# Scoring two short row blocks in the unused part of another block's PSUM banks

## The chip, the cores and the metric

The kernel runs on one core of one Trainium2 chip. The metric is the device time of one execution in microseconds. The core has a matrix engine (PE, with its weight loads shown apart as PEld), a vector engine (DVE), a scalar engine (ACT), a general engine (POOL) and SyncE (SP). Each of them runs its own list of instructions strictly in the order in which the program wrote it, and they wait for each other by semaphores.

## The reference

The reference is one layer of a decoder with two kinds of attention heads that share one input projection. All arithmetic is 32-bit floating point.

```python
def stick_breaking(q, k, v, q_pos, bias):
    z = einsum('bqhd,bshd->bhqs', q, k) * HEAD_DIM ** -0.5 + bias
    mask = s_pos[None, :] < q_pos[:, None]
    log_keep = where(mask, log_sigmoid(-z), 0.0)
    log_remain = cumsum(log_keep shifted by one, reverse=True)
    a = where(mask, exp(log_sigmoid(z) + log_remain), 0.0)
    return einsum('bhqs,bshd->bqhd', a, v)

def prompt_layer(x, ...):
    q_sb, k_sb, v_sb, g_sb, q_dl, k_dl, v_dl, g_dl = in_projection(rmsnorm(x), w_in)
    o_sb = stick_breaking_prompt(q_sb, k_sb, v_sb, sb_b)
    res = [dilated_prompt(q_dl, k_dl, v_dl, slopes, w, r) for (w, r) in ((128, 1), (512, 4), (2048, 16))]
    o_dl = combine_by_denominator(res)
    return x + rmsnorm(concat(gate * headnorm(o_sb), gate * headnorm(o_dl)) @ w_out), k, v, ...
```

The prompt has 1024 positions of width 1024. There are 8 stick-breaking heads and 8 dilated heads with 64 columns each. The three dilated windows are computed as one masked softmax with a table that is added to the scores. A smaller part, the same layer for 8 sequences of 8 new tokens with cached keys, runs at the end and is not touched by the change.

## The kernel before, in words

**Phases.** The heads are taken in pairs, since two heads of 64 columns fill the 128 rows of the matrix engine. There are four pairs of stick-breaking heads ("sb") and four of dilated heads ("dl"), taken in turn: sb 0, dl 0, sb 1, dl 1 and so on. That makes eight phases. Phases 1 to 6 follow the same plan ("main"), phase 7 a second ("late") and phase 8 a third ("last").

**Slots.** A phase has 40 slots (`NS`). The program of each engine is written by a function `attention()` that goes through the slots and writes what belongs to each. Attention itself is made of 20 steps (`STEPS`); step k is turned by PE in slot 2k (`turn_rows`, L808, written T0 to T19 in this text; it transposes pieces of finished rows) and multiplied with V in slot 2k + 2 (`values`, L828 and L829). Between the turn and the values ACT and DVE split the turned piece in two parts (`low_part` is DVE's, L1436).

**Rows.** The 1024 query positions are 8 blocks n = 0 to 7 of 128 rows. Because of the causal mask block n has 128 (n + 1) key columns. `PAIRS` is the order in which blocks are scored: 6, 7, 5, 4, 3, 2, 1, 0. A "row (h, n)" is block n of head h of the pair. A block is scored in pieces of up to 512 columns, since a PSUM bank holds 512 columns. Piece (n, c) is columns 512 c and up of block n, so blocks 4 to 7 have two pieces. One piece is one score visit of PE (`score`, L793): for each of the two heads three matmuls, head h into `sc_bank[:, h]`. Before a visit PE waits for `copied`, which DVE raises when it has copied the piece before out of the banks (`copy_scores`, L1459 and L1461 in an sb phase, L1467 in a dl phase).

**From a row's score to its turn.** For an sb row: DVE copies the scores; one slot later ACT takes exponential and logarithm (`soften`, L1125 and L1127); two slots after the copy DVE sums backwards (`running_sum`, L1482, a scan); three slots after it POOL subtracts (`difference`, L1721); four slots after it ACT takes the exponential (`probability`, L1132). Then PE may turn the row. For a dl row: copy with table and minimum, exponential on ACT (L1119), reciprocal and scaling on DVE (L1486, L1488). Step T8, in slot 16, is the first that needs row (0, 4).

**Banks and slots.** `PIECE_SLOT` gives each piece its slot. Negative slots lie in the phase before: blocks 6 and 7 of the next phase are scored in slots 25 to 34.

**Projection.** The input projection for the next phase is cut into units of three matmuls (L711 to L713). `shares()` lays the units over the slots so that the planned cost of all slots is even; `slot_cost()` charges a score visit three times its columns plus 300. When a group of units ends, ACT and DVE take it out of its bank, and POOL splits the next weights into a high part (L1695, a CAST) and a low part (L1697), one half `h` at a time: half 0 one slot after the group's end, half 1 two slots after.

**Names.** `sc_bank`, `proj_bank` and `o_bank` are PSUM; `work` holds the rows, `sums` the scans' buffers, `split` the parts of a turned piece, `small` single columns of statistics.

Of the kernel before, what the change touches and what calls it, by code (L numbers as in the profile page):

```python
# [40 lines left out]
LINEAR = 40.0  # L41
# [46 lines left out]
NBIG, NSMALL = len(BIG), len(SMALL)  # L88


PAIRS = (6, 7, 5, 4, 3, 2, 1, 0)
ROWS = [(h, n) for n in PAIRS for h in range(2)]
PIECES = [(n, c) for n in PAIRS for c in range(n // 4 + 1)]
NPIECES = 2 * len(PIECES)
STEPS = [(h, g, c) for g in (3, 2, 1, 0) for h in range(2) for c in range(g + 1)]
NROWS, NSTEPS = len(ROWS), len(STEPS)
# [20 lines left out]

NS = 2 * NSTEPS
HIGH_AT = {14 + 2 * e: e for e in range(8)}
PIECE_SLOT = [-15, -12, -9, -6, 2, 5, 8, 11, 14, 17, 20, 22]  # L120
LEAD_FROM = NS + PIECE_SLOT[0]
ROW_SLOT = [PIECE_SLOT[PIECES.index((n, n // 4))] + 2 * h for h, n in ROWS]


def pieces_at(s):
# [31 lines left out]
def slot_cost(s, first):  # L157

    cost = 0
    for _, p in pieces_at(s):  # L160
        cost += 3 * piece_columns(p) + 300
    if not first:
        if s % 2 == 0:
            cost += 260 * (step_columns(s // 2) // P)
        if s >= 2 and (s % 2 == 0 or s == NS - 1):
            cost += 2 * step_columns(s // 2 - 1)
    return cost
# [59 lines left out]
def before(x, n):  # L227

    return isinstance(x, int) and x < n


def hymba_step(nc, x_prompt, x_sample, cache_k_sb, cache_v_sb, cache_k_dil, cache_v_dil, page_table,
# [4 lines left out]
    with stack:  # L237
        main = ExitStack()

        def sb(name, shape, dt=F32, ctx=stack):  # L240
            return ctx.enter_context(nc.sbuf_tensor(name, shape, dt))
# [11 lines left out]
        eps_c = sb("eps_c", [P, 1])  # L253
        one_c = sb("one_c", [P, 1])
        pages = sb("pages", [1, 16], I32)
        small = sb("small", [P, 24])

        h_hi = sb("h_hi", [P, NK, TOK], F32R, main)
        h_lo = sb("h_lo", [P, NK, TOK], F32R, main)
# [19 lines left out]
        mask_t = sb("mask_t", [P, P], F32, main)  # L279
# [4 lines left out]
        tables = sb("tables", [P, 2, SEQ], F32, main)  # L284
# [42 lines left out]
        proj_bank, sc_bank, o_bank = ps  # L327
# [28 lines left out]
        scored = sem("scored")  # L356
# [330 lines left out]
        def _(pe):  # L687
# [92 lines left out]
            def score(kind, i, p):  # L780

                a, br = phase_of(kind, i) - 1, 0 if kind == "sb" else 1
                n, c = PIECES[p]
                if p == 0:
                    pe.wait_ge(big_free, NBIG * a + 6)
                if not (before(a, 1) and p == 0):
                    pe.wait_ge(copied, NPIECES * a + 2 * p)
                cols = piece_columns(p)
                qq, kk = slice(P * n, P * n + P), slice(512 * c, 512 * c + cols)
                for h in range(2):  # L790
                    for x, (q, k) in enumerate(((q_hi, k_hi), (q_hi, k_lo), (q_lo, k_hi))):
                        rows = slice(HD * h, HD * h + HD)
                        last = mm(sc_bank[:, h, 0:cols], q[br][rows, qq], k[br][rows, kk], start=(x == 0), stop=(x == 2))  # L793
                        if x == 2:
                            last.then_inc(scored, 1)

# [202 lines left out]
        def _(act):  # L999
# [113 lines left out]
            def soften(kind, i, r):  # L1113

                row, n = row_tile(r), P * (ROWS[r][1] + 1)
                h, m = ROWS[r]
                act.wait_ge(copied, NPIECES * (phase_of(kind, i) - 1) + 2 * PIECES.index((m, m // 4)) + h + 1)
                if kind == "dl":
                    av(row, row, ACT.Exp, scale=-1.0, bias=small[:, 4 + r % 4:5 + r % 4],  # L1119
                       accum_out=small[:, 8 + r % 4:9 + r % 4]).then_inc(dl_exp, 1)  # L1120
                    return
                tmp = sums[:, r % 2, 0:n]
                if not (before(i, 1) and r < 2):
                    act.wait_ge(sb_diff, NROWS * i + r - 1)
# [180 lines left out]
        def _(dve):  # L1305
            ve = nc.vector
# [132 lines left out]
            def copy_scores(kind, i, p):  # L1439

                n, c = PIECES[p]
                a, cols, final = phase_of(kind, i) - 1, piece_columns(p), c == n // 4
                if kind == "sb" and p == 0:
                    ve.tensor_copy(small[:, 20:22], bias_all[:, bass.ds(i * 2, 2)]).then_inc(bias_set, 1)
                    dve.wait_ge(bias_set, i + 1)
                if kind == "dl" and p == 0:
                    for h in range(2):
                        dve.wait_ge(table_in[h], 16 * i + 16)
                for h in range(2):
                    r = ROWS.index((h, n))  # L1450
                    when, step = FREE_AT[h, n]
                    if c == 0 and not (before(a, 1) and when < 0):
                        dve.wait_ge(turned, NSTEPS * (a + when) + step)
                    dve.wait_ge(scored, NPIECES * a + 2 * p + h + 1)
                    row = row_tile(r)[:, 512 * c:512 * c + cols]
                    if kind == "sb":
                        b, past = small[:, 20 + h:21 + h], cols - P if final else cols
                        if past:
                            ins = ve.tensor_scalar(row[:, 0:past], sc_bank[:, h, 0:past], b, LINEAR, ALU.add, ALU.min)  # L1459
                        if final:  # L1460
                            ins = ve.scalar_tensor_tensor(row[:, past:cols], sc_bank[:, h, past:cols], b, mask_t[:], ALU.add, ALU.min)  # L1461
                        ins.then_inc(copied, 1)
# [13 lines left out]

            def running_sum(kind, i, r):
# [371 lines left out]
```

## Time and profile before

| what | value |
|---|---|
| median of three runs | 880.16 us (879.92 to 882.42) |
| the profiled execution's own time | 880.76 us |
| its span in the trace | 879.0 us |
| PE busy | 814.6 us, 93% |
| DVE busy | 568.7 us, 65% |
| ACT busy | 471.3 us, 54% |
| POOL busy | 307.6 us, 35% |

The profiled execution took 0.60 us longer than the median, and 1.76 us of it lie outside the span. A share of 93% is a mean over a start (about 60 us), eight phases (about 85 to 710 us) and an end. A busy PE need not be at its peak: ends of matmuls are modelled, so in the tables below the distance from one start to the next says how long a matmul took. Where a row has a bracket, the engine stood idle before it for the time in the bracket, and the name behind the arrow is what it waited for.

### The profile page before, as it was taken

The page shows a single profiled execution, that of the slowest core. Times are in us where ns is not written, and L with a number is a line of the kernel's source. Part 1 is how long each engine was busy: PE and PEld are TensorE (multiplying, and loading weights), DVE is VectorE, ACT ScalarE, POOL GpSimd, SP SyncE. Part 2 cuts the span into 40 slices and gives each one's busy share as a digit, 9 for nine tenths or more (in the row PEclk, how much of TensorE's full clock was granted, in tenths as well). Part 3 has the DMA queues.
Part 4 walks back from the last instruction along what each step waited for, and adds up shares of the span by engine and source line. Part 5 has one row for each costly group of instructions (what it writes and reads, how often), then busy time and mean ns, then how long its engine had stood idle before and what let it go on. Part 6 is the DMA issues. An engine that isn't in the chain of part 4 may idle for free.

```text
span 879.0 us, 16551 instructions
## 1 busy us (share of the span) xinstructions
PE 814.6 (93%) x5544; PEld 715.1 (81%) x5544; DVE 568.7 (65%) x1164; ACT 471.3 (54%) x918; POOL 307.6 (35%) x254
## 2 busy tenths in 40 slices
PE   3999999999989999996999999989979669999997
PEld 2888889999878998996889989878968556777775
DVE  5747787676678776766687776768676953323433
ACT  6516665543666655455566544566664843444432
POOL 2225554121445422315364221444600750232321
PEclk9999999999999999999999999999999779999999
DMA  8131222123311222221221212312114934767711
GB/s 284 43 104 50 43 60 78 41 50 93 102 34 46 78 66 44 81 89 58 44 81 47 76 45 79 107 40 48 51 54 118 307 118 131 215 201 230 228 72 50
DMA packets 140249, 83.15 MB, mean 95 GB/s; under 512 B 44418, under 2 KB 134274, under 8 KB 139906
## 3 DMA queue, kind: packets, MB, share of 16 engines
q1 hardware_dynamic: 138498, 69.46, 27.8%
q10 hardware_dynamic: 1664, 12.58, 4.1%
q8 instruction: 47, 0.77, 0.4%
q14 instruction: 40, 0.33, 0.1%
HBM read 64.98 MB, written 25.43 MB: 103 GB/s over the span
## 4 chain that ended last, share of the span: by engine, by line
PE 71%; issue 12%; DVE 7%; ACT 6%; POOL 3%; DMA 1%; SPq 0%; DVEq 0%; POOLq 0%; ACTq 0%
PE proj_bank L711 12%; PE proj_bank L713 11%; PE proj_bank L712 11%; PE sc_bank L933 10%; PE sc_bank L793 6%; PE sc_bank L808 5%; PE o_bank L828 3%; PE o_bank L829 3%; PE proj_bank L835 2%; PE sc_bank L743 2%; PE o_bank L890 2%; POOL w_hi L1695 1%; DVE split L1436 1%; PE sc_bank L982 1%; DVE work L1482 1%
## 5 line engine op out<-in xcount | busy, mean ns | idle before, releaser
L711 PE MATMUL proj_bank<-h_hi,w_hi 128*128 128x384 f32 (+1 forms) x768 | 279.1, 363 | 0.0
L713 PE MATMUL proj_bank<-h_hi,w_lo 128*128 128x384 f32 (+1 forms) x768 | 253.2, 330 | 0.0
L712 PE MATMUL proj_bank<-h_lo,w_hi 128*128 128x384 f32 (+1 forms) x768 | 252.6, 329 | 0.0
L1436 DVE TENSOR_TENSOR split<-sc_bank,split 128x512 fp32r<-128x512 f32 (+1 forms) x160 | 101.3, 633 | 114.9 <-ACT split L1111 111.4
L711 PEld LDWEIGHTS proj_bank<-h_hi,w_hi 128*128 128x128 f32 x768 | 146.3, 190 | 19.9 <-issue 15.9
L1721 POOL TENSOR_TENSOR work<-work 128x896 f32<-128x896 f32 (+7 forms) x64 | 94.8, 1486 | 182.1 <-DVE work L1482 182.1
L712 PEld LDWEIGHTS proj_bank<-h_lo,w_hi 128*128 128x128 f32 x768 | 146.7, 191 | 3.4 <-issue 3.4
L713 PEld LDWEIGHTS proj_bank<-h_hi,w_lo 128*128 128x128 f32 x768 | 145.7, 190 | 0.0
L1111 ACT ACTIVATE split<-sc_bank 128x512 fp32r<-128x512 f32 (+1 forms) x160 | 87.7, 549 | 100.7 <-PE sc_bank L808 100.0
L1695 POOL CAST w_hi<-w_raw 128x512 fp32r<-128x512 f32 x64 | 50.5, 788 | 162.7 <-PE proj_bank L713 133.4
L828 PE MATMUL o_bank<-split,v_st 128*128 128x256 f32 x320 | 86.3, 291 | 20.9 <-DVE split L1436 20.4
L808 PE MATMUL sc_bank<-consts,work 128*128 128x128 f32 x576 | 92.9, 280 | 12.1 <-ACT work L1132 5.9
L1482 DVE TENSOR_TENSOR_SCAN work<-work 128x896 f32<-128x896 f32 (+7 forms) x64 | 91.7, 1443 | 8.9 <-ACT work L1127 8.9
L808 PEld LDWEIGHTS sc_bank<-consts,work 128*128 128x128 f32 x576 | 72.7, 144 | 19.6 <-ACT work L1132 7.3
L1697 POOL TENSOR_TENSOR w_lo<-w_raw,w_hi 128x512 fp32r<-128x512 f32 x64 | 86.6, 1353 | 5.1
L828 PEld LDWEIGHTS o_bank<-split,v_st 128*128 128x128 f32 x320 | 61.7, 193 | 31.2 <-DVE split L1436 25.7
L829 PE MATMUL o_bank<-split,v_st 128*128 128x256 f32 x320 | 80.3, 284 | 0.0
L1125 ACT ACTIVATE work<-work 128x896 f32<-128x896 f32 (+7 forms) x64 | 43.7, 683 | 41.7 <-POOL work L1721 24.2
L829 PEld LDWEIGHTS o_bank<-split,v_st 128*128 128x128 f32 x320 | 62.0, 194 | 0.5 <-issue 0.5
L1119 ACT ACTIVATE work<-work,small 128x896 f32<-128x896 f32 (+7 forms) x64 | 49.4, 772 | 22.0 <-DVE small L1474 17.9
L933 PE MATMUL sc_bank<-wo_hi,y_lo 128*128 128x512 f32 x128 | 52.4, 410 | 0.0
L933 PE MATMUL sc_bank<-wo_hi,y_hi 128*128 128x512 f32 x128 | 52.4, 409 | 0.0
(151 smaller groups left out, 1329.7 us busy)
## 6 DMA issues: line engine op xcount, KB each, us to landing
w_raw<-in_w_in_dram SPq DMA_DIRECT2D x64, 256.0 KB, 2.9
work<-in_x_prompt_dram SPq DMA_DIRECT2D x8, 512.0 KB, 8.4
tables<-in_c_prompt_table_dram ACTq DMA_DIRECT2D x8, 512.0 KB, 3.7
out_dram<-in_cache_k_dil_dram ACTq DMA_DIRECT2D x8, 512.0 KB, 4.1
out_dram<-in_cache_v_dil_dram ACTq DMA_DIRECT2D x8, 512.0 KB, 4.0
kc<-in_cache_k_sb_dram SPq DMA_DIRECT2D x64, 64.0 KB, 1.9
vc<-in_cache_v_sb_dram SPq DMA_DIRECT2D x64, 64.0 KB
wo_raw<-in_w_out_dram SPq DMA_DIRECT2D x8, 512.0 KB, 9.9
```

What stands on the lines that cost most here:

```text
L711: mm(o, w_hi[s][:, k, :], h_hi[:, k, c0:c0 + n_all], start=(k == 0), stop=False)
L712: mm(o, w_hi[s][:, k, :], h_lo[:, k, c0:c0 + n_all], start=False, stop=False)
L713: last = mm(o, w_lo[s][:, k, :], h_hi[:, k, c0:c0 + n_all], start=False, stop=(k == NK - 1))
L808: last = mm(bank[:, P * x:P * x + P], work[:, ROW_OFF[h, n] + P * kb:ROW_OFF[h, n] + P * kb + P], ident, start=True, stop=True, is_transpo ...
L828: mm(o, st, a_hi[:, k % 2, at], start=(c == 0 and x == 0), stop=False, skip_group_check=True)
L829: last = mm(o, st, a_lo[:, k % 2, at], start=False, stop=(c == g and x == 1), skip_group_check=True)
L933: last = mm(sc_bank[:, 2 * b + half, :], y[:, b, e, :], w[:, e, 512 * half:512 * half + 512], start=(e == 0 and p == 0), stop=(e == 7 and ...
L1111: av(a_hi[:, k % 2, 0:n], turn_bank(name, ("T", k), odd)[:, 0:n], ACT.Copy).then_inc(high_set, 1)
L1436: ve.tensor_tensor(a_lo[:, k % 2, 0:n], turn_bank(name, ("T", k), odd)[:, 0:n], a_hi[:, k % 2, 0:n].bitcast(F32), ALU.subtract).then_inc(l ...
L1482: ve.tensor_tensor_scan(back, back, back, 0.0, ALU.add, ALU.max).then_inc(sb_sum, 1)
L1697: gp.tensor_tensor(w_lo[t % 2][:, ks, :], w_raw[:, h], w_hi[t % 2][:, ks, :].bitcast(F32), ALU.subtract)\
L1721: gp.tensor_tensor(row_tile(r), row_tile(r), sums[:, r % 2, 0:P * (ROWS[r][1] + 1)], ALU.subtract)\
```

## The change

Four pieces share two visits. Piece (1, 0), 256 columns, is scored right behind piece (5, 1), 256 columns, into the other half of the same two banks; piece (2, 0), 384 columns, right behind piece (4, 1), 128 columns. PE does not wait for `copied` between the two pieces of such a visit, and DVE's copy of the first waits for the scores of both. A phase has ten visits in place of twelve. The order of the rows becomes 6, 7, 5, 1, 4, 2, 3, 0, and the row slots of blocks 1 and 2 lie 3 behind their piece's slot. Block 1 is scored in slot 5 (before: 20), block 2 in slot 11 (17), block 3 in slot 17 (14), block 0 in slot 20 (22). Blocks 6, 7, 5 and 4 keep their slots. The planner no longer charges 300 for the two joined pieces. The minima of dl rows have eight columns in `small` in place of four. The core of the diff:

```diff
-PAIRS = (6, 7, 5, 4, 3, 2, 1, 0)
+PAIRS = (6, 7, 5, 1, 4, 2, 3, 0)
+BESIDE = {(1, 0): (5, 1), (2, 0): (4, 1)}
...
-PIECE_SLOT = [-15, -12, -9, -6, 2, 5, 8, 11, 14, 17, 20, 22]
+PIECE_SLOT = [-15, -12, -9, -6, 2, 5, 5, 8, 11, 11, 17, 20]
-ROW_SLOT = [PIECE_SLOT[PIECES.index((n, n // 4))] + 2 * h for h, n in ROWS]
+ROW_SLOT = [PIECE_SLOT[PIECES.index((n, n // 4))] + 2 * h + (3 if (n, 0) in BESIDE else 0) for h, n in ROWS]
...
+def piece_at(p):
+    at = piece_columns(PIECES.index(BESIDE[PIECES[p]])) if PIECES[p] in BESIDE else 0
+    return slice(at, at + piece_columns(p))
...
-        cost += 3 * piece_columns(p) + 300
+        cost += 3 * piece_columns(p) + (0 if PIECES[p] in BESIDE else 300)
...
-                if not (before(a, 1) and p == 0):
+                if not (before(a, 1) and p == 0) and PIECES[p] not in BESIDE:
                     pe.wait_ge(copied, NPIECES * a + 2 * p)
...
-                        last = mm(sc_bank[:, h, 0:cols], q[br][rows, qq], k[br][rows, kk], start=(x == 0), stop=(x == 2))
+                        last = mm(sc_bank[:, h, piece_at(p)], q[br][rows, qq], k[br][rows, kk], start=(x == 0), stop=(x == 2),
+                                  skip_group_check=True)
...
-                    dve.wait_ge(scored, NPIECES * a + 2 * p + h + 1)
+                    shared = PIECES[p] in BESIDE.values()
+                    dve.wait_ge(scored, NPIECES * a + 2 * (p + shared) + h + 1)
+                    bank = sc_bank[:, h, piece_at(p)]
...
-                    low = small[:, 4 + r % 4:5 + r % 4] if c == 0 else small[:, r % 4:r % 4 + 1]
+                    low = small[:, 24 + r % 8:25 + r % 8] if c == 0 else small[:, r % 4:r % 4 + 1]
```

The order of the other engines follows from the slots. POOL, first phase, from slot 11 on, as it was; the CAST pairs are the two halves of the weight split, and the last row is the difference of row (0, 4):

```order
L1688 ISA
L1690 ISA [waits w_loaded0]
L1695 CAST w_hi<-w_raw 128x512 [waits big_done]
L1696 ISA
L1697 TENSOR_TENSOR w_lo<-w_raw,w_hi 128x512 [waits w_hi_set]
L1695 CAST w_hi<-w_raw 128x512 [waits w_loaded1,big_done]
L1696 REGISTER_ALU
L1697 TENSOR_TENSOR w_lo<-w_raw,w_hi 128x512 [waits w_hi_set]
L1720 REGISTER_ALU
L1721 TENSOR_TENSOR work<-work 128x640 [waits sb_sum]
```

And as it is now:

```order
L1702 ISA [waits w_loaded0]
L1707 CAST w_hi<-w_raw 128x512 [waits big_done]
L1708 ISA
L1709 TENSOR_TENSOR w_lo<-w_raw,w_hi 128x512 [waits w_hi_set]
L1732 REGISTER_ALU
L1733 TENSOR_TENSOR work<-work 128x256 [waits sb_sum]
L1707 CAST w_hi<-w_raw 128x512 [waits w_loaded1,big_done]
L1708 REGISTER_ALU
L1709 TENSOR_TENSOR w_lo<-w_raw,w_hi 128x512 [waits w_hi_set]
L1732 REGISTER_ALU
L1733 TENSOR_TENSOR work<-work 128x640 [waits sb_sum]
```

Both differences of block 1 (128x256) have come in ahead of the difference of row (0, 4): the first, not in these rows, stands ahead of the first half of the weight split, the second is now between the two halves, so that the second half stands between it and the difference of row (0, 4).

DVE in the same place as it was, from the end of taking the third K group out of its bank (L1341) by the copies of piece (4, 1) and the low part of a step to the scan of row (0, 4):

```order
L1341 STREAM_TRANSPOSE stage<-proj_bank 128x320 [waits stage_out0]
L1454 REGISTER_ALU
L1461 SCALAR_TENSOR_TENSOR work<-sc_bank,small,mask_t 128x128 [waits scored]
L1454 REGISTER_ALU
L1461 SCALAR_TENSOR_TENSOR work<-sc_bank,small,mask_t 128x128 [waits scored]
L1435 REGISTER_ALU
L1436 TENSOR_TENSOR split<-sc_bank,split 128x512 [waits high_set]
L1480 REGISTER_ALU
L1482 SCALAR_TENSOR_TENSOR work<-work 128x640 [waits sb_ln]
```

And as it is now (line numbers are 10 to 12 higher in the changed file):

```order
L1343 REGISTER_ALU [waits big_done]
L1345 TENSOR_TENSOR k_lo<-proj_bank,k_hi 128x256 [waits hi_set]
L1347 ISA
L1347 COPY samp<-proj_bank 128x64
L1350 REGISTER_ALU
L1351 STREAM_TRANSPOSE stage<-proj_bank 128x320 [waits stage_out0]
L1445 REGISTER_ALU
L1446 TENSOR_TENSOR split<-sc_bank,split 128x512 [waits high_set]
L1492 REGISTER_ALU
L1494 SCALAR_TENSOR_TENSOR work<-work 128x256 [waits sb_ln]
L1492 REGISTER_ALU
L1494 SCALAR_TENSOR_TENSOR work<-work 128x640 [waits sb_ln]
```

A scan of row (1, 1), 256 columns, is now ahead of the scan of row (0, 4). The copies of (4, 1) moved ahead of the K group, and the copies of (2, 0), which stood far behind, are between them and the K group.

## Rows read from the trace of the kernel before

**Rows 1.** Page, first part: busy us (share of the span), instructions.
```profile
PE 814.6 (93%) x5544; PEld 715.1 (81%) x5544; DVE 568.7 (65%) x1164; ACT 471.3 (54%) x918; POOL 307.6 (35%) x254
```

**Rows 2.** Waits of PE: engine, tile, line, releaser: us in total, times, longest.
```profile
PE sc_bank L808 <- ACT work L1132: 5.9, 7, 1.2
```

**Rows 3.** Timeline of PE, two visits: start, us, engine, line, operation, shapes, count.
```profile
174.55 0.28 PE L828 MATMUL o_bank<-split,v_st 128*128 128x256 f32 x1
174.67 0.28 PE L829 MATMUL o_bank<-split,v_st 128*128 128x256 f32 x1
174.88 0.39 PE L793 MATMUL sc_bank<-k_hi,q_hi 64*128 64x256 f32 x2
...
175.43 0.44 PE L711 MATMUL proj_bank<-h_hi,w_hi 128*128 128x384 f32 x1
175.71 0.34 PE L712 MATMUL proj_bank<-h_lo,w_hi 128*128 128x384 f32 x1
175.89 0.34 PE L713 MATMUL proj_bank<-h_hi,w_lo 128*128 128x384 f32 x1
...
181.34 0.50 PE L793 MATMUL sc_bank<-k_hi,q_hi 64*128 64x512 f32 x2
...
182.24 0.39 PE L828 MATMUL o_bank<-split,v_st 128*128 128x256 f32 x1
```

**Rows 4.** Timeline of PE at T8 of phase 3; idle time before it in the bracket.
```profile
281.32 0.44 PE L808 MATMUL sc_bank<-consts,work 128*128 128x128 f32 x2 [1.18 <-ACT work L1132]
```

**Rows 5.** Timeline of DVE in phase 3, ahead of the scan of row (0, 4).
```profile
270.78 0.69 DVE L1436 TENSOR_TENSOR split<-sc_bank,split 128x512 fp32r<-128x512 f32 x1 [1.23 <-ACT split L1111]
...
273.90 0.56 DVE L1461 SCALAR_TENSOR_TENSOR work<-sc_bank,small,mask_t 128x128 f32<-128x128 f32 x2
274.39 0.68 DVE L1436 TENSOR_TENSOR split<-sc_bank,split 128x512 fp32r<-128x512 f32 x1
275.88 1.63 DVE L1482 TENSOR_TENSOR_SCAN work<-work 128x640 f32<-128x640 f32 x1 [0.81 <-ACT work L1127]
```

**Rows 6.** Timeline of POOL in phase 3, weight split and difference of row (0, 4).
```profile
271.41 1.13 POOL L1695 CAST w_hi<-w_raw 128x512 fp32r<-128x512 f32 x1
...
274.18 0.61 POOL L1695 CAST w_hi<-w_raw 128x512 fp32r<-128x512 f32 x1
274.87 1.29 POOL L1697 TENSOR_TENSOR w_lo<-w_raw,w_hi 128x512 fp32r<-128x512 f32 x1
277.59 1.57 POOL L1721 TENSOR_TENSOR work<-work 128x640 f32<-128x640 f32 x1 [1.43 <-DVE work L1482]
```

**Rows 7.** Lines by shape, DVE, phases 1 to 7: count, busy us, mean ns, idle before.
```profile
L1459 DVE TENSOR_SCALAR work<-sc_bank,small 128x256 f32<-128x256 f32 x14 | 6.6, 470 | 0.0
...
L1482 DVE TENSOR_TENSOR_SCAN work<-work 128x256 f32<-128x256 f32 x8 | 6.3, 782 | 0.0
```

**Rows 8.** The same of POOL.
```profile
L1721 POOL TENSOR_TENSOR work<-work 128x256 f32<-128x256 f32 x8 | 6.0, 752 | 15.7 <-DVE work L1482 15.7
```

**Rows 9.** Timeline of PE, waits at the ends of phases 2 and 6.
```profile
247.61 0.39 PE L828 MATMUL o_bank<-split,v_st 128*128 128x256 f32 x1 [2.39 <-DVE split L1436]
...
580.44 0.39 PE L828 MATMUL o_bank<-split,v_st 128*128 128x256 f32 x1 [2.33 <-DVE split L1436]
```

**Rows 10.** Windows behind those waits: stretch, PE, PEld, DVE, ACT, POOL busy, PE clock.
```profile
247.70:250.00 2.30, 2.06 (x14) 1.93 (x15) 2.30 (x2) 0.69 (x1) 0.16 (x1) 1.00 0.00 0
581.30:584.50 3.20, 3.16 (x12) 3.16 (x12) 2.53 (x5) 1.04 (x3) 1.84 (x1) 0.50 0.00 0
```

**Rows 11.** Window of phase 8, DVE alone: length, busy (instructions), PE clock, DMA share.
```profile
684.40:702.30 17.90, 17.42 (x43) 0.77 0.94 318
```

**Rows 12.** PE behind that window.
```profile
707.19 0.58 PE L828 MATMUL o_bank<-split,v_st 128*128 128x256 f32 x1 [5.10 <-DVE split L1436]
```

**Rows 13.** Lines by shape, DVE, in that window.
```profile
L1488 DVE TENSOR_SCALAR work<-work,small 128x256 f32<-128x256 f32 x2 | 1.8, 892 | 0.1
...
L1467 DVE CUSTOM_DVE_ANT_0 work<-sc_bank,tables 128x384 f32<-128x384 f32 x2 | 1.0, 546 | 0.0
```

More of the change, by code:

```diff
@@ L255, in hymba_step @@
         pages = sb("pages", [1, 16], I32)
-        small = sb("small", [P, 24])
+        small = sb("small", [P, 32])
         h_hi = sb("h_hi", [P, NK, TOK], F32R, main)
@@ L1118, in soften @@
                 if kind == "dl":
-                    av(row, row, ACT.Exp, scale=-1.0, bias=small[:, 4 + r % 4:5 + r % 4],
+                    av(row, row, ACT.Exp, scale=-1.0, bias=small[:, 24 + r % 8:25 + r % 8],
                        accum_out=small[:, 8 + r % 4:9 + r % 4]).then_inc(dl_exp, 1)
@@ L1458, in copy_scores @@
                         if past:
-                            ins = ve.tensor_scalar(row[:, 0:past], sc_bank[:, h, 0:past], b, LINEAR, ALU.add, ALU.min)
+                            ins = ve.tensor_scalar(row[:, 0:past], bank[:, 0:past], b, LINEAR, ALU.add, ALU.min)
                         if final:
-                            ins = ve.scalar_tensor_tensor(row[:, past:cols], sc_bank[:, h, past:cols], b, mask_t[:], ALU.add, ALU.min)
+                            ins = ve.scalar_tensor_tensor(row[:, past:cols], bank[:, past:cols], b, mask_t[:], ALU.add, ALU.min)
                         ins.then_inc(copied, 1)
@@ L1464, in copy_scores @@
                     hold(dve, "dve")
-                    low = small[:, 4 + r % 4:5 + r % 4] if c == 0 else small[:, r % 4:r % 4 + 1]
+                    low = small[:, 24 + r % 8:25 + r % 8] if c == 0 else small[:, r % 4:r % 4 + 1]
                     at = 1024 - P * (n + 1) + 512 * c
-                    ins = ve.tensor_tensor_reduce(out=row, in0=sc_bank[:, h, 0:cols], in1=tables[:, h, at:at + cols],
+                    ins = ve.tensor_tensor_reduce(out=row, in0=bank, in1=tables[:, h, at:at + cols],
                                                   scale=1.0, scalar=3.0 * FAR, op0=ALU.add, op1=ALU.min, accum_out=low)
@@ L1472, in copy_scores @@
                         r = ROWS.index((h, n))
-                        dve.wait_ge(row_min, 8 * i + r + 1)
-                        ve.tensor_tensor(small[:, 4 + r % 4:5 + r % 4], small[:, 4 + r % 4:5 + r % 4], small[:, r % 4:r % 4 + 1], ALU.min)\
+                        dve.wait_ge(row_min, 8 * i + 2 * [m for m in PAIRS if m > 3].index(n) + h + 1)
+                        ve.tensor_tensor(small[:, 24 + r % 8:25 + r % 8], small[:, 24 + r % 8:25 + r % 8], small[:, r % 4:r % 4 + 1], ALU.min)\
                             .then_inc(copied, 1)
```

## The prediction

> **What bounds the kernel now.** I read the page's first part, then PE's waits, then the timelines of PE, DVE and POOL around the longest of these waits, and last the windows of phase 8. PE is busy for 93% of the span [rows 1], so the reader is to see that in most stretches time is won by giving PE less to do, and lost by letting it wait. In the list of PE's waits one line belongs to the rows this change moves: seven waits, 5.9 us, for the last exponential of an sb row [rows 2]. The timeline shows one of them at T8 of phase 3: PE is ready, and row (0, 4) comes 1.18 us later [rows 4]. So in sb phases T8 is set by the chain of row (0, 4) on DVE, POOL and ACT and not by PE: whatever is put into that chain moves T8 by its full length, and whatever is taken from PE ahead of T8 only makes the wait longer. In dl phases I found no wait there. Phase 8 is another case: over 17.90 us DVE is busy for 17.42 [rows 11], and right behind it PE waits 5.10 us [rows 12]; there DVE is the bound.
>
> **What two visits less save on PE.** A visit of 256 columns lasts 0.55 us from its first start to the next line's (175.43 - 174.88), one of 512 columns 0.90 (182.24 - 181.34) [rows 3]. Both rows say x2: the two heads start together. Two visits of 256 columns joined are the matmuls of one of 512: 2 x 0.55 - 0.90 = 0.20 saved. Each visit also costs at its ends: the entry takes 0.21 (174.88 - 174.67) where the step before took 0.12, and the first projection matmul behind it 0.28 (175.71 - 175.43) where the next took 0.18. That is 0.09 + 0.10 more. Sum: 0.39 a visit; 128 beside 384 columns also gives 512, and I take it at the same price. Two visits a phase: 0.8 us. If a joined visit should not run like one of 512 columns, the least is the two ends, 0.4 a phase.
>
> **Where that counts.** In dl phases 2, 4 and 6 nothing of the changed rows is waited for, so PE passes it on: 3 x 0.8 = -2.4. In sb phases, ahead of T8 the two joined visits add 0.90 - 0.55 and about as much again (0.4), and the visit of block 3 (384 columns, 0.90 at most, with its ends) goes behind it: ahead of T8 PE has about 0.2 less, which the wait eats, and 0.6 less behind T8, which is kept.
>
> **The chain of row (0, 4) in an sb phase: DVE.** In phase 3 DVE ran from the low part at 270.78, which itself waited for ACT, to the scan of row (0, 4) at 275.88 with 0.81 of idle time before the scan [rows 5]. Between the same two points now stand in addition the scan of (0, 1), 0.78, the scan of (1, 1), 0.78 [rows 7], and the copies of (2, 0): two of 256 columns at 0.47 [rows 7] and two masked ones of 128 that together took 0.56 [rows 5], 1.5. That is 3.06; the idle 0.81 takes some of it, and 2.25 are left at most. So the scan of (1, 1) ends between 277.4 (if DVE loses only 1.5: starts of neighbours lie nearer than their durations) and 278.1.
>
> **POOL.** Before, both halves of the weight split were done by 276.16 (274.87 + 1.29), and POOL then waited 1.43 for the scan of (0, 4) [rows 6]. Now the difference of (1, 1), 0.75 [rows 8], is ahead of the second half, and that half ahead of the difference of (0, 4). From 277.4 to 278.1: + 0.75, + CAST 0.61 and low part 1.29 [rows 6], that is 280.05 to 280.75; + 1.57 for the difference of (0, 4) [rows 6], 281.6 to 282.3; from the end of that difference to T8 it took 2.16 (281.32 - 279.16), so T8 starts at 283.8 to 284.5 in place of 281.32: 2.5 to 3.2 later. Were POOL not in the way, DVE alone would give 1.5 to 2.25, and if the slack hid everything, nothing. I take 2.5: the copies' means come from stretches where they stand beside other work, and I have counted no gap as usable but the one before the scan. Queued behind T8 are PE's own projection units and values: all wait with it. Per sb phase +2.5 - 0.6 = +1.9, four times +7.6. The other differences move up; none was late before, so I put them at nothing.
>
> **The clock after the longer wait.** T8's wait would be 1.18 + 2.5 + 0.2, nearly 4 us. Behind the wait of 2.39 us at 247.61 [rows 9] the granted clock was 1.00, 2.4 GHz; behind that of 2.33 at 580.44 it was 0.50, 1.2 GHz, for 3.2 us [rows 10], which is 1.6 us of work lost. A wait of nearly 4 us is longer than both, so I let the clock fall behind three of the four: +4.8. Bounds: 0 and four times, 6.4.
>
> **Phase 8.** What DVE does for blocks 1 and 2 there goes to earlier slots, ahead of the full stretch: copies of (2, 0), 1.0, those of (1, 0), less than that, and the two scalings of block 1, 1.8 [rows 13], up to 3.8 in all. Some 1.0 of it will land inside the stretch again, since it begins soon after: -2.8, between 0 and -3.8.
>
> **Copies and the wider `small`.** The number of copies, scans and exponentials is the same; DVE's copy of (5, 1) waits for three matmuls more a head, some 0.35 us, covered by the visit's long way ahead of its chain. If that cover were missing, row (1, 5) would be 0.35 later, and nothing waits for it before T8.
>
> **Sum.** -2.4 + 7.6 + 4.8 - 2.8 = +7.2 on the profiled execution's 880.76, that is 887.96; it took 0.60 more than the median, so 887.4, which I set at 887.3.
>
> **A rule weighed.** The CAST at 271.41 took 1.13 us beside vector instructions with two inputs in SBUF; the one at 274.18 took 0.61 [rows 6] beside a low part that reads one input from PSUM [rows 5]. The Trainium skill (SBUF — State Buffer, "Who interferes with whom") says that a DVE instruction with two SBUF inputs contends with a GpSimd instruction that reads SBUF, and that one holds the shared ports while the other is blocked; these two rows agree. By it the second half of the split, which now falls beside the scan of (0, 4), would start only when that scan has ended, and T8 would be later still; the next paragraph's first case prices that from rows.
>
> **Rivals.**
> A. POOL is held up by the scan. The split's second half would begin at 277.4 + 0.75 and finds the scan of (0, 4), 1.63 [rows 5], under way; the longer CAST row, 1.13 in place of 0.61, is the least that this adds. T8 +3.4 (2.5 + 0.5, and DVE at its longer end by 0.4), and the clock falls behind all four: 4 x (3.4 - 0.6) + 6.4 - 2.4 - 2.8 = +12.4, 892.5. For it: the CAST rows. Against: most splits are not beside a scan.
> B. T8 does not get later, and the time is faster. The place is DVE and POOL between slots 10 and 14: DVE is 65% busy, POOL 35% [rows 1], and if copies and scans of block 1 find idle time that I have not seen, the chain of (0, 4) keeps its time. Then each phase keeps at least 0.6: -2.4 - 2.4 - 2.8 = -7.6, 872.5. The turn from faster to slower lies where T8 is about 1.9 us later without a fall of the clock (4 x 1.3 = 5.2). Against: DVE's rows leave 0.81 only.
> C. Only DVE is late, by 1.5 less what ACT's earlier ending gives back, say 1.2, and the clock holds: 4 x 0.6 - 5.2 = -2.8, 877.3. For it: POOL's split may run while DVE is still copying.
> D. T8 is later by about 2 and the clock falls once or not at all: within 0.3% of 880.16.
> E. The joined visits give only their ends, 0.4: +1.2 in dl and +1.6 in sb phases on the forecast, 890.
>
> **How the numbers follow.** The forecast has 0.42, A 0.12, B 0.17, C 0.13, D 0.11, E 0.05. A measurement of this kernel can tell about 0.3%, 2.6 us, from no change. Faster is B and C, 0.30; same is D, 0.11; slower is the forecast, A and E, 0.59. The range reaches from B's 872 to A's 893, since both signs hold much of the chance. The forecast's own range is 883 (two falls of the clock fewer, 3.2, and phase 8 at -3.8) to 890 (T8 later by 3.2, 4 x 0.7 more).
>
> **What would show it.** In the profile after, each step is read from one place. Joined visits: a score visit of 0.90 us with six matmuls a head and no wait between. T8: the wait of PE for the exponential in phases 1, 3, 5 and 7 should be 3 to 4.5 us and not about 1. DVE: the scan of row (0, 4) 1.5 to 2.3 us further from the low part of T5. POOL: a CAST between the two differences of 256 and 640 columns. Clock: stretches of 0.50 behind T8. Phase 8: PE's wait of 5.10 us shrinks by 2 to 3. The prediction is wrong if T8's wait stays near 1 us, then case B holds; or if it grows and the clock stays at 1.00, then C or D.

## The result and the profile after

The changed kernel takes 901.73 us (median of four runs, 900.46 to 902.26) against 880.18 us for the kernel before: a ratio of 1.0237 with a 95% interval of 1.0217 to 1.0257. It is slower, as forecast, but by three times as much: the prediction said 887.3, at most 893. The profiled execution took 901.46 us, its span is 899.7.

PE's busy time hardly moved (page, first part; it answers to [rows 1]):

```profile
PE 818.2 (91%) x5544; PEld 721.7 (80%) x5544; DVE 570.5 (63%) x1164; ACT 471.7 (52%) x918; POOL 310.2 (34%) x254
```

PE's waits (the columns are those of [rows 2]) grew by 16.0 us in the line for the last exponential of an sb row, from 5.9 to 21.9:

```profile
PE sc_bank L818 <- ACT work L1142: 21.9, 7, 5.3
```

To see where time went, the reader takes the start of T0 of each phase from PE's timeline (L818 in this file) and compares the distances from one phase to the next:

| stretch | before us | after us | change |
|---|---|---|---|
| phases 1, 3, 5, 7 (sb) | 80.2, 80.4, 82.6, 76.1 | 86.1, 87.9, 86.7, 81.4 | +5.9, +7.5, +4.1, +5.3 |
| phases 2, 4, 6 (dl) | 83.2, 86.6, 83.2 | 82.4, 85.8, 82.4 | -0.8, -0.8, -0.8 |
| phase 8 and the end | 221.5 | 222.4 | +0.9 |
| ahead of phase 1 | 85.1 | 84.6 | -0.5 |

The sum, before rounding, is +20.7. Inside the sb phases (phases 1, 3, 5, 7 in this order) the change is +4.0, +4.1, +4.0, +4.1 from T7 to T8; +2.2, +2.5, +1.1, +3.4 from T8 to T9; -0.2, -0.3, -0.2, -0.8 from T9 to the next phase; and -0.1, +1.2, -0.8, -1.4 from T0 to T7, where the clock of the phase's first microseconds differs from one execution to the next.

**T8 of phase 3.** PE's row answers to [rows 4]: the wait is 4.97 us in place of 1.18.

```profile
291.15 0.48 PE L818 MATMUL sc_bank<-consts,work 128*128 128x128 f32 x1 [4.97 <-ACT work L1142]
```

T7 starts at 276.0 in the kernel before and at 281.7 here, so rows are compared 5.7 us apart. DVE, answering to [rows 5]; the scan of (0, 4) is the row with 640 columns:

```profile
276.99 0.69 DVE L1446 TENSOR_TENSOR split<-sc_bank,split 128x512 fp32r<-128x512 f32 x1 [1.60 <-ACT split L1121]
277.60 0.68 DVE L1494 TENSOR_TENSOR_SCAN work<-work 128x256 f32<-128x256 f32 x1
...
279.94 0.60 DVE L1473 SCALAR_TENSOR_TENSOR work<-sc_bank,small,mask_t 128x128 f32<-128x128 f32 x2
280.46 0.47 DVE L1471 TENSOR_SCALAR work<-sc_bank,small 128x256 f32<-128x256 f32 x1
280.85 0.34 DVE L1473 SCALAR_TENSOR_TENSOR work<-sc_bank,small,mask_t 128x128 f32<-128x128 f32 x1
...
282.65 0.65 DVE L1446 TENSOR_TENSOR split<-sc_bank,split 128x512 fp32r<-128x512 f32 x1
...
283.82 1.46 DVE L1494 TENSOR_TENSOR_SCAN work<-work 128x640 f32<-128x640 f32 x1
```

The low part at 276.99 is the one of [rows 5] (1.23 and 1.60 of waiting for ACT before them); counted from T7 it comes 0.47 later than there. Behind it come the scan of (0, 1), the copies of (4, 1), those of (2, 0), and at 283.23 the scan of (1, 1), with no idle time left; the scan of (0, 4) starts at 283.82, 2.2 later than before. Of this 1.73 lie between the low part and the scan (6.83 in place of 5.10). The 0.47 come from PE's list: the matmuls of the head norm (L752), for which ACT waits ahead of the high part, now start 0.86 ahead of T5 and started 1.30 ahead, since a projection unit no longer stands between.

POOL, answering to [rows 6]:

```profile
283.98 1.84 POOL L1733 TENSOR_TENSOR work<-work 128x256 f32<-128x256 f32 x1 [2.10 <-DVE work L1494]
285.76 0.61 POOL L1707 CAST w_hi<-w_raw 128x512 fp32r<-128x512 f32 x1
286.45 1.26 POOL L1709 TENSOR_TENSOR w_lo<-w_raw,w_hi 128x512 fp32r<-128x512 f32 x1
287.67 1.54 POOL L1733 TENSOR_TENSOR work<-work 128x640 f32<-128x640 f32 x1
```

The difference of (1, 1), 256 columns, takes 1.84 us here, where the mean before was 0.75 [rows 8]; then come the second half of the split and the difference of (0, 4).

**Behind T8.** The windows (columns as in [rows 10]; the last two are the share and the rate of the DMA engines) show PE without work for 4.8 us, then two stretches behind T8:

```profile
286.20:291.00 4.80, 0.00 (x0) 0.00 (x0) 2.64 (x2) 3.62 (x7) 3.29 (x4) 0.94 0.12 18
291.10:294.60 3.50, 3.45 (x14) 3.45 (x14) 1.56 (x2) 1.63 (x3) 1.10 (x2) 0.50 0.26 66
294.60:298.30 3.70, 3.70 (x19) 2.80 (x18) 1.66 (x4) 0.13 (x1) 0.98 (x1) 0.64 0.77 229
```

The clock is at 0.50, 1.2 GHz, for 3.5 us and at a mean of 0.64 in the 3.7 us behind: longer than the 3.2 us of [rows 10]. It fell within the wait, so the first window has a mean of 0.94. Windows laid closer show one low stretch of 6.7 us in phases 1, 3 and 7 (phase 3 in the first row) and a shorter one in phase 5 (second row):

```profile
290.50:297.20 6.70, 6.05 (x22) 5.19 (x23) 2.27 (x5) 2.22 (x4) 2.55 (x2) 0.50 0.56 161
464.60:467.80 3.20, 2.83 (x11) 2.83 (x11) 1.05 (x2) 1.94 (x4) 1.39 (x1) 0.50 0.14 26
```

**A joined visit** on PE, that of (4, 1) and (2, 0), answering to [rows 3]:

```profile
276.08 0.33 PE L802 MATMUL sc_bank<-k_hi,q_hi 64*128 64x128 f32 x2
276.24 0.28 PE L802 MATMUL sc_bank<-k_lo,q_hi 64*128 64x128 f32 x2
276.35 0.28 PE L802 MATMUL sc_bank<-k_hi,q_lo 64*128 64x128 f32 x2
276.46 0.39 PE L802 MATMUL sc_bank<-k_hi,q_hi 64*128 64x384 f32 x2
276.69 0.34 PE L802 MATMUL sc_bank<-k_lo,q_hi 64*128 64x384 f32 x2
276.86 0.34 PE L802 MATMUL sc_bank<-k_hi,q_lo 64*128 64x384 f32 x2
277.13 0.41 PE L720 MATMUL proj_bank<-h_hi,w_hi 128*128 128x320 f32 x1
```

It has six matmuls a head and no wait, and lasts 1.05 us where I put 0.90; the other kind, 256 beside 256 columns, lasts 0.92.

**Phase 8.** PE's wait for the low part of T6 is longer, 3.39 us against 1.26 (before in the first row, after in the second); the wait of 5.10 us [rows 12], which was to shrink by 2 to 3, is 4.87 (third row):

```profile
684.41 0.39 PE L828 MATMUL o_bank<-split,v_st 128*128 128x256 f32 x1 [1.26 <-DVE split L1436]
706.36 0.39 PE L838 MATMUL o_bank<-split,v_st 128*128 128x256 f32 x1 [3.39 <-DVE split L1446]
727.92 0.58 PE L838 MATMUL o_bank<-split,v_st 128*128 128x256 f32 x1 [4.87 <-DVE split L1446]
```

ACT's timeline shows where the longer wait for T6 starts (idle time in the bracket):

```profile
704.14 0.42 ACT L1040 ACTIVATE turn<-turn 128x256 f32<-128x256 f32 x1 [3.80 <-DVE turn L1366]
```

And DVE's what stands ahead there:

```profile
702.66 0.56 DVE L1479 CUSTOM_DVE_ANT_0 work<-sc_bank,tables 128x384 f32<-128x384 f32 x1
703.14 0.08 DVE L1479 DVE_READ_ACCUMULATOR2_ANT small<- 128x1 f32 x1
...
703.62 0.42 DVE L1366 TENSOR_SCALAR turn<-proj_bank 128x256 f32<-128x256 f32 x1
```

ACT's list has the gate's exponential (L1040) ahead of the high part of T6. It waits 3.80 us for DVE's copy of the gate's columns (L1366), and ahead of that DVE now copies (2, 0), 0.56 and 0.55. From T0 to T19 phase 8 takes 1.8 us more than before; the end behind it, which the change does not touch, takes 0.8 less in this execution.

### The profile page after: what moved, and what is told of

Its sections match the earlier page's. It is cut to its first block, busy times and chain, and to the rows that moved or that the text cites. A ratio compares the mean times of both kernels' runs of the same rounds, so it can differ in the third digit from the quotient of the medians.

```text
span 899.7 us, 16539 instructions
## 1 busy us (share of the span) xinstructions
PE 818.2 (91%) x5544; PEld 721.7 (80%) x5544; DVE 570.5 (63%) x1164; ACT 471.7 (52%) x918; POOL 310.2 (34%) x254
## 4 chain that ended last, share of the span: by engine, by line
PE 61%; issue 17%; POOL 8%; DVE 7%; ACT 5%; DMA 1%; SPq 0%; POOLq 0%; DVEq 0%; ACTq 0%
PE proj_bank L720 10%; PE sc_bank L943 10%; PE proj_bank L722 9%; PE proj_bank L721 9%; PE sc_bank L802 5%; PE sc_bank L818 5%; POOL work L1733 4%; PE o_bank L838 3%; PE o_bank L839 2%; POOL w_hi L1707 2%; POOL w_lo L1709 2%; PE proj_bank L845 2%; PE o_bank L900 2%; DVE work L1494 1%; PE sc_bank L992 1%
## 5 line engine op out<-in xcount | busy, mean ns | idle before, releaser
L1733 POOL TENSOR_TENSOR work<-work 128x896 f32<-128x896 f32 (+7 forms) x64 | 101.2, 1584 | 180.3 <-DVE work L1494 180.3
L818 PE MATMUL sc_bank<-consts,work 128*128 128x128 f32 x576 | 95.6, 287 | 28.8 <-ACT work L1142 21.9
L838 PE MATMUL o_bank<-split,v_st 128*128 128x256 f32 x320 | 87.9, 295 | 25.2 <-DVE split L1446 25.0
L818 PEld LDWEIGHTS sc_bank<-consts,work 128*128 128x128 f32 x576 | 74.2, 147 | 40.4 <-ACT work L1142 23.3
L1494 DVE TENSOR_TENSOR_SCAN work<-work 128x896 f32<-128x896 f32 (+7 forms) x64 | 96.7, 1521 | 1.4 <-ACT work L1137 1.4
L838 PEld LDWEIGHTS o_bank<-split,v_st 128*128 128x128 f32 x320 | 63.2, 197 | 36.8 <-DVE split L1446 29.0
L1709 POOL TENSOR_TENSOR w_lo<-w_raw,w_hi 128x512 fp32r<-128x512 f32 x64 | 83.6, 1306 | 5.1
L839 PE MATMUL o_bank<-split,v_st 128*128 128x256 f32 x320 | 82.1, 289 | 0.0
L839 PEld LDWEIGHTS o_bank<-split,v_st 128*128 128x128 f32 x320 | 63.6, 199 | 0.5 <-issue 0.5
L1471 DVE TENSOR_SCALAR work<-sc_bank,small 128x512 f32<-128x512 f32 (+3 forms) x80 | 45.3, 582 | 11.1 <-PE sc_bank L802 10.8
```

The lines of the kernel that those rows point to most:

```text
L818: last = mm(bank[:, P * x:P * x + P], work[:, ROW_OFF[h, n] + P * kb:ROW_OFF[h, n] + P * kb + P], ident, start=True, stop=True, is_transpo ...
L838: mm(o, st, a_hi[:, k % 2, at], start=(c == 0 and x == 0), stop=False, skip_group_check=True)
L839: last = mm(o, st, a_lo[:, k % 2, at], start=False, stop=(c == g and x == 1), skip_group_check=True)
L1494: ve.tensor_tensor_scan(back, back, back, 0.0, ALU.add, ALU.max).then_inc(sb_sum, 1)
L1709: gp.tensor_tensor(w_lo[t % 2][:, ks, :], w_raw[:, h], w_hi[t % 2][:, ks, :].bitcast(F32), ALU.subtract)\
L1733: gp.tensor_tensor(row_tile(r), row_tile(r), sums[:, r % 2, 0:P * (ROWS[r][1] + 1)], ALU.subtract)\
```

## The experiments

All are compared with the kernel before, on the chip on which they ran.

**1. The chain in nearly the old order.** Rows and pieces are taken apart: pieces, visits and copies stay, the chain gets an order of its own.

```diff
-ROWS = [(h, n) for n in PAIRS for h in range(2)]
+CHAIN = (6, 7, 5, 4, 2, 3, 1, 0)
+ROWS = [(h, n) for n in CHAIN for h in range(2)]
-ROW_SLOT = [...]
+ROW_SLOT = [-12, -10, -6, -4, 5, 7, 11, 13, 14, 16, 17, 19, 20, 22, 22, 24]
```

(`small` gets 16 columns each for the dl minima and sums, here and wherever the chain has its own order.)

> The joined visits and their copies stay where the changed kernel has them; only the chain behind the copies (exponential, scan, difference, last exponential) takes the rows in the order 6, 7, 5, 4, 2, 3, 1, 0, so that no scan or difference of block 1 stands ahead of row (0, 4). Theory 1 (the two scans and the two differences of block 1, with the half of the weight split that now stands between, make row (0, 4) late): the copies of (2, 0) alone remain, 1.33 us against 0.81 of idle time, so T8's wait falls from 4.96 to about 2.0 us in phases 1, 3, 5 and 7, and the time to about 877. Rival (the joined visits themselves, their copies or PE's order make T8 late): the wait stays above 3.5 us and the time above 895.

886.63 us, ratio 1.0057 (1.0038 to 1.0075). T8 in phase 3:

```profile
282.77 0.33 PE L819 MATMUL sc_bank<-consts,work 128*128 128x128 f32 x1 [1.72 <-ACT work L1143]
```

The wait is 1.72 in phases 1, 3 and 5 and 1.73 in phase 7, a little under the 2.0 expected, and T8 comes 0.5 later than before in place of 4.1. So the chain's order, not the joined visit, makes T8 late. The time is 10 us above the forecast. About half of that is a new wait at T14, which I had not foreseen:

```profile
307.49 0.33 PE L819 MATMUL sc_bank<-consts,work 128*128 128x128 f32 x1 [0.77 <-DVE split L1447]
```

With the scans of block 3 (512 columns) later than before, POOL's difference of (0, 1) comes behind a weight split; ACT's exponential of (0, 0) waits for it, and behind that in ACT's list stands the high part of T12, and behind the one of (1, 0) that of T13. Against the changed kernel that costs 1.0 to 1.5 us a phase between T9 and T14, 5.2 in all; 3.5 more than before lie in phase 8 and the end.

**2. Copies of (2, 0) three slots later.** As 1, and DVE copies (2, 0) in slot 14: `COPY_SLOT = {(2, 0): 14}`.

> As the run before, and DVE copies piece (2, 0) out of the banks three slots later, behind the scan of row (0, 4). Theory 1: nothing is left ahead of that scan that was not there in the kernel before, T8's wait is 1.2 to 1.4 us, and the visits' saving of 0.7 a phase comes through: 872 to 875. Rival (the joined visits make T8 late): no change against the run before.

883.72 us, ratio 1.003 (1.0012 to 1.0048). T8's wait is 1.47 to 1.51, T8 0.2 to 0.3 later than before: in this order the copies are worth 0.2. The wait at T14 stayed (1.3 a phase), so the time was missed again.

**3. Both halves of the split together.** The changed kernel; POOL's loop does both halves behind the third K group at once:

```diff
-                            split_after(ended[0], group, j, h)
+                            for x in ((0, 1) if h == 0 else ()) if (group, j) == ("K", 2) else (h,):
+                                split_after(ended[0], group, j, x)
```

> The changed kernel, but POOL does both halves of the weight split that follows the third K group one after the other, ahead of the second difference of block 1; nothing else moves. Theory 1 with POOL as its larger half: the split's second half, 0.61 + 1.27 us, leaves the place between the differences of (1, 1) and (0, 4), T8 comes about 1.9 us earlier, wait about 3.1 us, time 890 to 895. Rival (DVE's scans alone set T8): T8's wait stays at 4.9 to 5.0, time 901 to 902.

898.78 us, ratio 1.021 (1.0177 to 1.0243). T8's wait is 4.18 (4.50 in phase 7), and T8 comes 3.3 later than before, so only 0.8 of the 1.9 came back. POOL's timeline in phase 3:

```profile
281.04 0.60 POOL L1707 CAST w_hi<-w_raw 128x512 fp32r<-128x512 f32 x1
281.73 1.29 POOL L1709 TENSOR_TENSOR w_lo<-w_raw,w_hi 128x512 fp32r<-128x512 f32 x1
...
283.64 1.84 POOL L1733 TENSOR_TENSOR work<-work 128x256 f32<-128x256 f32 x1 [0.63 <-DVE work L1494]
```

DVE's scan of (0, 4) in the same kernel:

```profile
283.48 1.46 DVE L1494 TENSOR_TENSOR_SCAN work<-work 128x640 f32<-128x640 f32 x1
```

The split is done by 283.0 and still the difference of (1, 1) cannot go faster: it ends at 285.48, 0.54 behind the end of the scan (283.48 + 1.46 = 284.94). In the changed kernel it ends at 285.82, 0.54 behind 285.28. Both theories of this experiment are wrong in part: the split is in the way, but under it lies the scan.

**4. PE kept busy during the wait.** Ahead of T8 in sb phases:

```diff
+                    if first == 0 and kind == "sb" and s == 16:
+                        pe.wait_ge(copied, NPIECES * (ph - 1) + 2 * PIECES.index((3, 0)))
+                        for x in range(18):
+                            for h in range(2):
+                                rows = slice(HD * h, HD * h + HD)
+                                mm(sc_bank[:, h, :], q_hi[br][rows, 0:P], k_hi[br][rows, 0:512], start=True, stop=True, ...)
```

> The changed kernel with 18 pairs of score matmuls of 512 columns (about 0.24 us a pair) put in front of T8 in the sb phases, into banks whose content is no longer needed; they only give PE work during its wait. Theory 1 says that T8 is set by the chain on DVE, POOL and ACT, so T8 starts at the same distance from slot 14 (9.4 us); if the lower clock behind T8 comes from the wait, the granted clock behind T8 stays 1.00 and 2 to 2.5 us a phase come back: 892 to 894. Rival (the clock falls for what follows T8 and not for the wait): the stretch of 0.50 stays and the time is 901 to 902 or more.

893.48 us, ratio 1.0136 (1.0104 to 1.0168). T8 starts as late as in the changed kernel (4.1 to 4.2 more than before from T7), and behind it the clock stays up:

```profile
289.60:293.10 3.50, 3.50 (x23) 3.02 (x24) 2.04 (x3) 1.63 (x3) 1.57 (x2) 1.00 0.27 66
293.10:296.80 3.70, 3.70 (x29) 3.66 (x28) 3.02 (x7) 2.90 (x6) 0.45 (x1) 1.00 0.78 231
```

From T8 to T9 the four phases take -0.3, -0.3, -0.2 and +0.7 against before, together 9.2 less than the changed kernel. The medians agree, each against the kernel before on its own chip: 12.3 above it in place of 21.55, which is 9.25 less. T8 is as late and the clock stays, so it is PE's idle time in the wait that makes the clock fall; that the filled work is useless does not matter to it.

**5 and 6. One joined visit alone.** `PAIRS = (6, 7, 5, 1, 4, 3, 2, 0)` with `BESIDE = {(1, 0): (5, 1)}`, and `PAIRS = (6, 7, 5, 4, 2, 3, 1, 0)` with `BESIDE = {(2, 0): (4, 1)}`; blocks that are not joined have a visit of their own: in 5 block 3 in slot 14 and block 2 in slot 17 as before, block 0 in slot 20 as in the changed kernel; in 6 block 3 in slot 17 as in the changed kernel, blocks 1 and 0 in slots 20 and 22 as before.

> One part alone: only piece (1, 0) is joined to (5, 1), and block 1 goes through the chain ahead of block 4 as in the changed kernel; block 2 keeps its own visit in slot 17 and its place in the chain. Theory 1 (block 1's scans and differences, with the split between them, are most of what makes row (0, 4) late): T8's wait stays at 4.0 to 4.6 us in phases 1, 3, 5 and 7, time 893 to 898. Rival (the copies of (2, 0) are the larger part): T8's wait falls below 3 us, time below 889.

> The other part alone: only piece (2, 0) is joined to (4, 1); block 1 keeps its own visit in slot 20 and its place in the chain behind block 4. Theory 1: T8's wait is 1.6 to 1.9 us (as in the run with the order 6, 7, 5, 4, 2, 3, 1, 0), time 880 to 885. Rival (the copies of (2, 0) are the larger part): T8's wait above 3 us, time above 890.

Block 1 alone: 896.73 us, ratio 1.0178 (1.0163 to 1.0194); T8's wait is 4.20 to 4.94, T8 comes 3.0 to 4.3 later. Block 2 alone: 881.48 us, ratio 1.0014 (1.0004 to 1.0025); T8's wait is 1.15 to 1.19, below the 1.6 to 1.9 expected, and T8 is not later at all. Its sb phases are still 0.3 to 0.5 longer than before, with a wait of 0.4 to 0.5 at T14 in three of them (0.13 in phase 7).

T8 in phase 3, block 1 alone:

```profile
288.06 0.44 PE L818 MATMUL sc_bank<-consts,work 128*128 128x128 f32 x1 [4.21 <-ACT work L1142]
```

And block 2 alone:

```profile
280.68 0.33 PE L818 MATMUL sc_bank<-consts,work 128*128 128x128 f32 x1 [1.18 <-ACT work L1142]
```

Dl phases are 0.3 to 0.6 shorter in each, about half of the 0.8 with both. Block 1 alone costs 16.1 of the 21.55 us, block 2 alone 0.8. The rest appears only with both: T8 comes 1.0 later with both than with block 1 alone in phases 1, 3 and 5. A likely reason, which no run isolates, is that the copies of (2, 0) alone fit into the idle 0.81 us of [rows 5], and behind block 1's scans no idle time is left.

**7 and 8. The very chain of the kernel before.** As 1 and 2 with `CHAIN = (6, 7, 5, 4, 3, 2, 1, 0)`, the row slots of before, and (3, 0) scored in slot 14 (in 8 in slot 15, with its rows in 15 and 17), (0, 0) in 22.

> Both joined visits and their copies as in the changed kernel, but the chain has the very order and slots of the kernel before (6, 7, 5, 4, 3, 2, 1, 0), piece (3, 0) is scored in slot 14 again and (0, 0) in slot 22. In the earlier run with the order 6, 7, 5, 4, 2, 3, 1, 0 a new wait came at T14 (slot 28), 1.4 us a phase, behind the longer scans of block 3. Theory 1: T8's wait about 1.7 us and no new wait at slot 28, so each sb phase is 0 to 0.3 shorter than before and each dl phase 0.7 shorter; with 1.5 to 2 more in phase 8, 878 to 881. Rival (the new wait is a matter of the joined visits and not of the order of blocks 3 and 2): 883 to 887.

> As the run before, with the copies of (2, 0) three slots later (behind the scan of row (0, 4)) and piece (3, 0) in slot 15. Theory 1: nothing of the change is left ahead of row (0, 4); T8's wait 1.2 to 1.5 us, sb phases 0.2 to 0.6 shorter than before, dl phases 0.7 shorter, time 876 to 880. Rival (the joined visits give nothing in sb phases whatever the chain): sb phases as long as before, 880 to 882.

Both missed: 883.81 us, ratio 1.0034 (1.0023 to 1.0044), and 891.7, ratio 1.0117 (1.01 to 1.0133). In 7 T8's wait was 2.25, not 1.7 (1.73 in phase 7 alone), and in phases 1 and 5 the clock fell behind it (T8 to T9 1.3 longer than before). The time of 7 lies in its rival's range, and a wait of 0.4 to 0.5 at T14 stayed in phases 1, 3 and 5, where 1 had 0.8 to 0.9: the order of blocks 3 and 2 makes about half of that wait. In 8 the visit of (3, 0) found its banks not yet copied, a wait of the kind that the late copies make:

```profile
282.10 0.50 PE L811 MATMUL sc_bank<-k_hi,q_hi 64*128 64x512 f32 x2 [1.77 <-DVE work L1482]
```

A joined visit holds the banks until its second piece is copied; a late copy needs a later next visit. In 2 that was slot 17.

**9. Blocks 1 and 0 two slots later.** As 2, with the last four row slots 22, 24, 24, 26.

> As the run with the late copies of (2, 0) and the chain order 6, 7, 5, 4, 2, 3, 1, 0, with the rows of blocks 1 and 0 two slots later (22, 24 and 24, 26). There a wait of 0.8 us came at T14 (slot 28) in the sb phases, because ACT's exponential of row (0, 0) stands ahead of the high part of T12 and waits for POOL, which is busy with a weight split. Theory 1: that wait goes, the sb phases become 0.3 shorter than before in place of 1.0 longer, dl phases stay 0.7 shorter, 877 to 880. Rival (the wait comes from PE having less to do between T8 and T14, not from that queue): it stays, 882 to 885.

875.79 us against 881.50, ratio 0.9932 (0.9911 to 0.9952): 0.7% faster than the kernel before, the interval clear of 1, and a little below the 877 to 880 expected. No wait at T14 is left, so theory 1 holds; sb phases change by -0.4, +0.4, -1.4 and +0.1 (-0.3 in three and +0.2 in phase 7 without what lies ahead of T7), dl phases by -0.7 to -1.1, phase 8 up to T19 by -1.6. PE's busy time is 6.6 less than before [rows 1]:

```profile
PE 808.0 (93%) x5544; PEld 713.5 (82%) x5544; DVE 564.5 (65%) x1164; ACT 471.2 (54%) x918; POOL 305.1 (35%) x254
```

**10 and 11. Phase 8 without POOL's output-weight split beside it.** In the kernel before and in the changed one POOL first waits for T12: `pool.wait_ge(turned, NSTEPS * 7 + 13)`.

> The kernel before, with POOL's split of the output weights held until T12 of phase 8 is turned (slot 24); it otherwise runs beside DVE's scalings there. If that split stretches them (a scaling takes up to 1.4 us in that stretch and 0.35 to 0.6 ahead of it), they fall to 0.3 to 0.6 us and PE's waits between T7 and T12 in phase 8 go from 3.9 us to under 1.5; the waits behind T12 may grow. If DVE's own work is the bound there, the waits stay above 3.

> The changed kernel with the same hold. If the prediction's reason for a gain in phase 8 (DVE's work for blocks 1 and 2 goes to earlier slots, where it has room) was right and only POOL's work beside it hid that, phase 8 from its start to T12 is now 1 to 3 us shorter than in the kernel before with the same hold. If the copies of (2, 0) ahead of the gate's columns are what counts, it is longer by about 1 us, as without the hold.

882.8 us, ratio 1.0017 (1.0003 to 1.0032), and 905.23 (two runs), ratio 1.0269 (1.024 to 1.0299). In 10 PE's waits behind T7 and before T12 fall from 1.26, 0.54 and 2.44 us to 1.24, 0.54 and 0.99: less than the one theory expected, more than the other. Scalings of 384 columns in the same stretch of phase 8 in the kernel before, 1278 ns on the mean:

```profile
L1488 DVE TENSOR_SCALAR work<-work,small 128x384 f32<-128x384 f32 x2 | 2.6, 1278 | 0.1
```

And with the hold, 422:

```profile
L1488 DVE TENSOR_SCALAR work<-work,small 128x384 f32<-128x384 f32 x2 | 0.8, 422 | 0.1
```

POOL's split stretches them, and phase 8 up to T14 is 1.9 shorter without it (given back later, when POOL itself is late). But from T0 to T14 the changed kernel takes 1.2 more than the one before, and with the hold in both 2.5 more. So POOL did not hide a gain; in this order there was none.

## Why the prediction was wrong

Its direction and its mechanism hold: T8 of the sb phases waits for row (0, 4), whose chain block 1 has entered, and the clock falls within the wait. Three sizes failed: T8, the clock and phase 8.

**"I take 2.5" for T8: it was 4.0 to 4.1, four times, 16.2 in place of 10.** On DVE the scan of (0, 4) starts 2.2 later, close to the bound of 2.25 that I had worked out and then not taken; that it comes so close is partly luck, since DVE's own part is 1.73 and the other 0.47 come from PE's list, a term that I did not have. On POOL I priced the difference of (1, 1) at its mean of 0.75 [rows 8], and it took 1.84, since it now runs beside the scan of (0, 4); the split and the difference of (0, 4) took 1.87 and 1.54 as forecast, and T8 followed 1.94 behind in place of 2.16. So 3.2, the upper end, + 1.09 - 0.22 = 4.1. Case A had the right mechanism, POOL held up by that scan, on the wrong instruction: I looked at the CAST, and the difference stands ahead of it. Experiments 1, 5 and 6 show that it is mainly block 1's chain; experiment 3 that the scan and not only the split is in the way. In all four sb phases of the changed kernel and of experiments 3, 4 and 5 the difference of (1, 1) runs into the scan of (0, 4) and ends 0.52 to 0.54 behind the scan's end. The Trainium skill's rule (SBUF — State Buffer, "Who interferes with whom"), by which a DVE instruction with two SBUF inputs and a GpSimd instruction that reads SBUF contend for a port pair that one of them holds alone, agrees: in phase 3 the scan began 0.16 ahead of the difference (283.82 and 283.98). I had used it to price a rival, and not asked it of each POOL instruction in the new order.

**The clock, "three of the four: +4.8".** It fell four times, for 9.1 in all, 2.3 each on the mean and not 1.6: I took the loss from a low stretch of 3.2 us behind a wait of 2.33 [rows 9, 10], and here it was twice as long in three phases of four. Against experiment 4, where the clock stays, the long stretches cost 2.4 to 2.7 and the short one of phase 5 cost 1.3. That experiment shows that this is the wait's doing. A longer stretch stood in the trace of the kernel before, and I did not use it: at T0 of phase 5 PE waits 3.56 us, soon behind a wait of 2.34, and the clock is low for 6.7 us:

```profile
414.10:420.80 6.70, 5.33 (x18) 5.33 (x19) 2.77 (x6) 3.96 (x7) 6.54 (x6) 0.50 0.07 19
```

Against the 9.1 stand -1.2 from T0 to T7 of the sb phases. In experiments 3 and 11, whose joined visits and chain order are those of the changed kernel, this stretch is +0.7 and +0.5 against before, so I take it for a difference between executions and not for the change.

**Phase 8, "-2.8": it was +0.9 with the end.** DVE is busy there, but two of PE's waits hang on the order of its list, and the copies of (2, 0) came ahead of the gate's columns, for which ACT and behind it PE wait: moved later (experiment 2 against 1), PE's wait for T6's low part falls from 2.66 to 1.59; with block 2 joined alone (experiment 6) it is 2.65, with block 1 alone 1.65. From T0 to T19 block 2 alone makes the phase 2.2 longer, block 1 alone 0.3 shorter, both 1.8 longer: the loss is block 2's, and block 1's earlier work gives next to nothing. PE's waits on copied banks (0.54 and 2.44) are gone, and others have come. Experiments 10 and 11 exclude that POOL's split hid the gain; what else bounds the last part of the phase was not taken apart.

**The visits: right.** Dl phases gave 0.8 each (-2.4 as forecast). Behind T8 the sb phases gave 0.5 in three phases and 0.1 in phase 7 where the clock stays (experiment 4), for a forecast of 0.6. The joined visits last 0.92 and 1.05 and not 0.90.

The terms: sb phases 16.2 from T7 to T8 and -1.5 behind T9, +14.7 (forecast 7.6); clock 9.1 and -1.2 ahead of T7, +8.0 (4.8); dl -2.4 (-2.4); phase 8 and the end +0.9 (-2.8); ahead of phase 1 -0.5 (0): +20.7 for +7.2.

## What to carry to other kernels

An order of work that is shared by several engines should be taken apart before it is changed: the joined visits only needed another order on PE, and the harm came from scans and differences that were moved along with them (experiment 9 keeps the visits, leaves those behind the row that sets the end, and is 0.7% faster than the kernel before). Where a row's chain sets the end, price each instruction that comes ahead of it beside what will run on the other engines at that moment, not at its mean. A wait of PE costs twice where the clock falls in it, and the second price should be taken from a row of like length: behind T8 it was 0.8 us a phase on the mean in experiment 7 (waits of 1.7 to 2.25), 1.7 in experiment 3 (4.2 to 4.5) and 2.3 in the changed kernel (5.0 to 5.3), with single places between 0 and 2.7.

## What was not expected of the hardware

A difference of 256 columns on POOL took 1.84 us beside a scan of 640 columns on DVE, against a mean of 0.75 [rows 8]. It ended just over 0.5 behind the scan, and so did, in the kernel before, one difference of 256 columns in each sb phase that ran into a scan of 128 columns: there the whole took 0.77, and the mean did not show it. Scalings of 384 columns on DVE took 1278 ns beside POOL's split and 422 ns without. In waits of about 5 us the clock fell to 1.2 GHz in all four sb phases, for 6.7 us in three of them, and 18 pairs of matmuls in each wait, whose results nobody reads, gave 9.2 us back over four phases.
